# Combining the expert outputs of a two-layer block: four plain f32 products for eight in two parts

### What is the reference?

```python
def _moe(h, router_w, router_b, w_gate_up, b_gate_up, w_down, b_down):
    logits = t @ router_w + router_b
    top_val, top_idx = lax.top_k(logits, TOP_K)          # 4 of 32
    gates = jax.nn.softmax(top_val, axis=-1)
    ...
    gu = jnp.einsum('nrd,ndf->nrf', xb, w_gate_up[block_e]) + b_gate_up[block_e][:, None, :]
    gate = jnp.minimum(gu[..., :EXPERT_FF], SWIGLU_LIMIT)
    up = jnp.clip(gu[..., EXPERT_FF:], -SWIGLU_LIMIT, SWIGLU_LIMIT)
    act = (up + 1.0) * gate * jax.nn.sigmoid(SWIGLU_ALPHA * gate)
    y = jnp.einsum('nrf,nfd->nrd', act, w_down[block_e]) + b_down[block_e][:, None, :]
    ...
    out = jnp.einsum('tkd,tk->td', y_assign, gates.astype(y.dtype))
```

### What does the change do?

The scaled down product is kept once, as plain float32 (`y`). ScalarE writes its left 512 columns and VectorE its right 512, each straight from the bank of the down product, and neither waits for the other. In the last group of a layer VectorE writes the third quarter and ScalarE the fourth. `combine` multiplies `y` by `home` with both in float32: four products of 512 columns per group. The counters that the engines wait on follow. The same is done in the loop for left-over experts. The core of the diff:

```diff
-        y_hi = sb("down_part", D, dt=F32R)
+        y = sb("down_out", D)
-        home = sb("slot_home", SEQ, dt=F32R)
-        y_lo = [sb("down_rest_a", FF * 2, dt=F32R), y_lo1]
+        home = sb("slot_home", SEQ)
...
                 def combine_columns(h, c0, c1):
                     for t in range(TT):
-                        for part in (y_hi[:, h * 512 + c0:h * 512 + c1], y_lo[h][:, c0:c1]):
-                            mm = pe.matmul(bank[4 + 2 * t + h][:, c0:c1], home[:, t * P:t * P + P], part,
-                                           start=False, stop=False, skip_group_check=True)
+                        mm = pe.matmul(bank[4 + 2 * t + h][:, c0:c1], home[:, t * P:t * P + P],
+                                       y[:, h * 512 + c0:h * 512 + c1], start=False, stop=False, skip_group_check=True)
...
                         if last and h:
                             pe.wait_ge(*y_q.at(l, 1))
-                            pe.wait_ge(*ylo_q.at(l, 1))
                             combine_columns(1, 0, 256)
-                        pe.wait_ge(*y_rd.at(l, 2 * p.n + h + 1))
-                        pe.wait_ge(*ylo_ok.at(l, 2 * p.n + h + 1))
+                        pe.wait_ge(*(right_y if h else left_y).at(l, p.n + 1))
...
-                def down_rest(p):
-                    for h in range(2):
...
-                        dve.wait_ge(*y_rd.at(l, 2 * p.n + h + 1))
-                        dve.scalar_tensor_tensor(y_lo[h][:, :], bank[1 + h][:, :], gcol[:, 0:1], y_hi[:, h * 512:h * 512 + 512],
-                                                 ALU.mult, ALU.subtract).then_inc(ylo_ok.sem, 1)
+                def right_out(p):
+                    dve.wait_ge(*gc_ok.at(l, p.n + 1))
+                    dve.wait_ge(*acc_ps.at(l, p.n))
+                    if p.n < GROUPS - 1:
+                        dve.wait_ge(*dn_ps.at(l, 2 * p.n + 2))
+                        dve.tensor_scalar(y[:, 512:D], bank[2][:, :], gcol[:, 0:1], None, ALU.mult).then_inc(right_y.sem, 1)
+                    else:
+                        dve.wait_ge(*dn_q.at(l, 1))
+                        dve.tensor_scalar(y[:, 512:768], bank[2][:, 0:256], gcol[:, 0:1], None, ALU.mult).then_inc(y_q.sem, 1)
...
-                def down_out(p):
-                    for h in range(2):
...
-                        act.activation(y_hi[:, h * 512:h * 512 + 512], bank[1 + h][:, :], ACT.Copy, scale=gcol[:, 0:1]
-                                       ).then_inc(y_rd.sem, 1)
+                def left_out(p):
+                    act.wait_ge(*gc_ok.at(l, p.n + 1))
+                    act.wait_ge(*acc_ps.at(l, p.n))
+                    act.wait_ge(*dn_ps.at(l, 2 * p.n + 1))
+                    act.activation(y[:, 0:512], bank[1][:, :], ACT.Copy, scale=gcol[:, 0:1]).then_inc(left_y.sem, 1)
+                    if p.n == GROUPS - 1:
+                        act.wait_ge(*dn_ps.at(l, 2 * p.n + 2))
+                        act.activation(y[:, 768:D], bank[3][:, 0:256], ACT.Copy, scale=gcol[:, 0:1]).then_inc(right_y.sem, 1)
```

More of the change, by code:

```diff
@@ L152, in build @@
         sm = sb("selection", 2, TT, SEQ, dt=F32R)
-        y_lo1 = sb("down_rest_b", FF * 2, dt=F32R)
+        sb("mixing_only_b", FF * 2)
         tokens = sb("tokens", 4 * D)
@@ L158, in build @@
         xT_job = tokens[:, 2 * D:2 * D + KD * P].rearrange("p (k s) -> p k s", k=KD)
-        y_hi = sb("down_part", D, dt=F32R)
+        y = sb("down_out", D)
         gm = sb("gates_by_slot", 2, TT, SEQ)
         ag = sb("act_turned", 2, P)
-        home = sb("slot_home", SEQ, dt=F32R)
-        y_lo = [sb("down_rest_a", FF * 2, dt=F32R), y_lo1]
+        home = sb("slot_home", SEQ)
+        sb("mixing_only_c", FF * 2)
         units = sb("units", 4 * FF)
@@ L278, in build @@
         third_in = counter("last_group_down_third_quarters", 64)
-        dn_q, y_q, ylo_q = (counter("last_third_quarter_product", 1), counter("last_third_quarter_first_part", 1),
-                            counter("last_third_quarter_second_part", 1))
+        dn_q, y_q = counter("last_third_quarter_product", 1), counter("last_third_quarter_scaled", 1)
         ms_ok = counter("squares_summed", 5)
@@ L326, in build @@
         gc_ok, home_ok = counter("slot_gates", GROUPS, base=1), counter("slot_homes", GROUPS, base=1)
-        ylo_ok = counter("down_second_part", 2 * GROUPS, base=1)
-        dn_ps, y_rd = counter("down_product", 2 * GROUPS, base=1), counter("down_first_part", 2 * GROUPS, base=1)
+        dn_ps = counter("down_product", 2 * GROUPS, base=1)
+        left_y, right_y = counter("down_left_scaled", GROUPS, base=1), counter("down_right_scaled", GROUPS, base=1)
         acc_ps, x_ok = counter("combined", GROUPS, base=1), counter("x_added", 4, base=3)
@@ L337, in build @@
                                             counter("job_slot_homes", 1), counter("job_slot_gates", 1))
-        job_dn, job_hi, job_lo = (counter("job_down_product", 2, base=1), counter("job_down_first_part", 2),
-                                  counter("job_down_second_part", 2, base=1))
+        job_dn, job_left, job_right = (counter("job_down_product", 2, base=1), counter("job_left_scaled", 1),
+                                       counter("job_right_scaled", 1, base=1))
         job_acc = counter("job_combined", 1, base=1)
@@ L777, in gather @@
                     if b != 3 and par is not None:
-                        pe.wait_ge(*ylo_ok.at(l, 2))
+                        pe.wait_ge(*left_y.at(l, 1))
                     if b == 3 and par is not None:
@@ L830, in turn @@
                     pe.wait_ge(*gm_ok.at(l, p.batch + 1))
-                    pe.wait_ge(*y_rd.at(l, 2 * p.n))
-                    pe.wait_ge(*ylo_ok.at(l, 2 * p.n))
+                    pe.wait_ge(*left_y.at(l, p.n))
+                    pe.wait_ge(*right_y.at(l, p.n))
                     for f in range(2):
@@ L1009, in finish @@
                     pe.wait_ge(*job_step.at(n, 3))
-                    pe.wait_ge(*y_rd.at(l, 2 * GROUPS))
-                    pe.wait_ge(*ylo_ok.at(l, 2 * GROUPS))
-                    pe.wait_ge(*job_lo.at(n, 0))
+                    pe.wait_ge(*left_y.at(l, GROUPS))
+                    pe.wait_ge(*right_y.at(l, GROUPS))
+                    pe.wait_ge(*job_right.at(n, 0))
                     for f in range(2):
@@ L1027, in finish @@
                     for h in range(2):
[L1028 to L1033, removed]
+                        pe.wait_ge(*(job_right if h else job_left).at(n, 1))
+                        mm = combine_columns(h, 0, 512)
                         if h == 0:
@@ L1047, in _ @@
             dve.sem_inc(x_ok.sem, 3)
-            for c in (gu_rd, act_ok, home_ok, ylo_ok, job_step, job_lo):
+            for c in (gu_rd, act_ok, home_ok, right_y, job_step, job_right):
                 dve.sem_inc(c.sem, 1)
@@ L1489, in group_turn @@
                     if before:
-                        down_rest(before)
+                        right_out(before)
                     if p.n == 1:
@@ L1597, in finish @@
                     dve.tensor_scalar(home[:, :], bank[2][:, 0:SEQ], 0.0, None, ALU.is_gt).then_inc(job_home.sem, 1)
-                    for h in range(2):
-                        dve.wait_ge(*job_hi.at(n, h + 1))
-                        dve.scalar_tensor_tensor(y_lo[h][:, :], bank[1 + h][:, :], gcol[:, 0:1], y_hi[:, h * 512:h * 512 + 512],
-                                                 ALU.mult, ALU.subtract).then_inc(job_lo.sem, 1)
+                    dve.wait_ge(*job_gc.at(n, 1))
+                    dve.wait_ge(*job_dn.at(n, 2))
+                    dve.tensor_scalar(y[:, 512:D], bank[2][:, :], gcol[:, 0:1], None, ALU.mult).then_inc(job_right.sem, 1)
                 for p in group[GROUPS - 2:]:
@@ L1606, in _ @@
                     homes(p)
-                    down_rest(p)
+                    right_out(p)
                 def another_job(j):
@@ L1628, in _ @@
         def _(act):
-            for c in (ag_ok, gc_ok, y_rd):
+            for c in (ag_ok, gc_ok, left_y):
                 act.sem_inc(c.sem, 1)
@@ L1756, in turned_out @@
                     act.copy(ag[:, :, :], bank[1][:, 0:SEQ].rearrange("p (n s) -> p n s", n=2)).then_inc(ag_ok.sem, 1)
-                    act.wait_ge(*ylo_ok.at(l, 2 * p.n))
+                    act.wait_ge(*right_y.at(l, p.n))
                     act.wait_ge(*gc_ok.at(l, p.n))
@@ L1791, in group_turn @@
                     if before:
-                        down_out(before)
+                        left_out(before)
                     if p.n == 1:
@@ L1817, in finish @@
                     act.copy(ag[:, :, :], bank[1][:, 0:SEQ].rearrange("p (n s) -> p n s", n=2)).then_inc(job_ag.sem, 1)
-                    act.wait_ge(*ylo_ok.at(l, 2 * GROUPS))
+                    act.wait_ge(*right_y.at(l, GROUPS))
+                    act.wait_ge(*y_q.at(l, 1))
                     act.wait_ge(*gc_ok.at(l, GROUPS))
-                    act.wait_ge(*job_lo.at(n, 0))
```

(8 more changed lines are left out.)

### What did one profiled run look like?

How to read it: one execution, slowest core, us unless ns; L and a number is a source line. 1 busy time by engine, 2 the same in 40 slices (tenths; PEclk the granted TensorE clock), 3 DMA queues, 4 the chain that set the end, 5 groups by cost and what they waited for, 6 DMA issues and landing times.

```text
span 681.0 us, 9688 instructions
## 1 busy us (share of the span) xinstructions
PE 649.0 (95%) x3506; PEld 331.3 (49%) x3506; DVE 306.7 (45%) x797; ACT 164.5 (24%) x403; POOL 74.7 (11%) x102
## 2 busy tenths in 40 slices
PE   6999999999999999999699999999999999999984
PEld 3478454635445444444255855555544444444422
DVE  1357773744453332223152976556454233332313
ACT  2013452312221111113121054241211122221111
POOL 1045423000000000000010662220000000000000
PEclk9999999999999999999999999999999999999997
DMA  8991196289999999999999507933999999999994
GB/s 330 430 423 79 69 426 258 78 325 394 403 425 423 426 424 425 430 418 421 406 422 431 221 1 294 383 140 141 419 388 394 429 425 421 428 422 423 421 414 167
DMA packets 30082, 234.95 MB, mean 345 GB/s; under 512 B 3344, under 2 KB 3984, under 8 KB 8912
## 3 DMA queue, kind: packets, MB, share of 16 engines
q1 hardware_dynamic: 30032, 234.29, 83.8%
HBM read 233.23 MB, written 1.05 MB: 344 GB/s over the span
## 4 chain that ended last, share of the span: by engine, by line
PE 75%; DMA 14%; SPq 4%; DVE 4%; issue 2%; POOL 0%; DVEq 0%; ACT 0%; POOLq 0%
PE bank L820 22%; DMA ring<-experts 12%; PE bank L849 9%; PE bank L679 7%; PE bank L578 7%; PE bank L786 7%; PE bank L592 6%; PE bank L876 4%; PE bank L606 4%; SPq L432 2%; DMA ring<-w_in 2%; PE bank L834 1%; PE bank L858 1%; PE bank L807 1%; PE bank L527 1%
## 5 line engine op out<-in xcount | busy, mean ns | idle before, releaser
L820 PE MATMUL bank<-ring,tokens 128*64 128x512 f32 (+1 forms) x768 | 142.4, 595 | 0.0
L1469 DVE TENSOR_SCALAR slot_home<-bank 128x256 fp32r<-128x256 f32 x26 | 11.0, 424 | 157.0 <-PE bank L836 157.0
L820 PE MATMUL bank<-gate_up_slot,tokens 128*64 128x512 f32 (+1 forms) x160 | 71.0, 595 | 3.6 <-DMA ring<-experts 3.6
L820 PEld LDWEIGHTS bank<-ring,tokens 128*64 128x64 f32 (+1 forms) x768 | 41.2, 123 | 67.3 <-issue 67.2
L820 PE MATMUL bank<-slot,tokens 128*64 128x512 f32 (+1 forms) x160 | 71.1, 595 | 0.0
L849 PE MATMUL bank<-ring,act_turned 128*64 128x512 f32 (+1 forms) x352 | 65.7, 597 | 0.9 <-ACT act_turned L1756 0.9
L786 PE MATMUL bank<-selection,token_parts 128*128 128x256 f32 x448 | 65.9, 292 | 0.0
L786 PEld LDWEIGHTS bank<-selection,token_parts 128*128 128x128 f32 x448 | 56.6, 190 | 18.2 <-issue 18.0
L1756 ACT COPY act_turned<-bank 128x256 f32<-128x256 f32 x26 | 9.7, 372 | 226.0 <-PE bank L836 226.0
L679 PE MATMUL bank<-area,hT 128*128 128x512 f32 x128 | 59.7, 604 | 1.0 <-DVE x L1233 1.0
L578 PE MATMUL bank<-ring,hT 128*128 128x512 f32 x128 | 56.8, 600 | 1.6 <-DMA ring<-w_in 1.4
(11 more groups left out here) (276 smaller groups left out, 867.9 us busy)
## 6 DMA issues: line engine op xcount, KB each, us to landing
ring<-experts SPq DMA_DIRECT2D x80, 1024.0 KB, 15.5
ring<-experts SPq DMA_DIRECT2D x24, 2048.0 KB, 21.2
ring<-w_in SPq DMA_DIRECT2D x15, 1152.0 KB, 19.3
slot<-experts SPq DMA_DIRECT2D x16, 1024.0 KB, 17.8
gate_up_slot<-experts SPq DMA_DIRECT2D x6, 2048.0 KB, 19.7
slot<-experts SPq DMA_DIRECT2D x6, 2048.0 KB, 20.9
area<-w_out SPq DMA_DIRECT2D x2, 4096.0 KB, 32.0
hT<-experts SPq DMA_DIRECT2D x8, 1024.0 KB, 20.4
```

The lines of the kernel that those rows point to most:

```text
L820: mm = pe.matmul(bank[0][c:c + w, :], xT[:, p.par, k, p.off + c:p.off + c + w], up_w[slot_of(j)][:, k * 2 * FF:(k + 1) * 2 * FF], start=False,
L1469: dve.tensor_scalar(home[:, :], bank[2][:, 0:SEQ], 0.0, None, ALU.is_gt).then_inc(home_ok.sem, 1)
```

### What were the times without the change?

| | |
|---|---|
| median of three runs | 682.3 us |
| the profiled execution's own time | 682.82 us |
| span of its trace | 681.0 us |
| TensorE matmuls busy | 649.0 us (95%), 3506 instructions |
| VectorE busy | 306.7 us (45%), 797 instructions |
| ScalarE busy | 164.5 us (24%), 403 instructions |
| mean DMA rate | 345 GB/s, 234.95 MB |
| mean granted TensorE clock | 0.995 |
| chain that ended last | TensorE 75%, DMA 14%, SyncE queue 4%, VectorE 4% |

### Did it help?

The edit cost 4.5% of the run time.

The change makes the kernel slower: 713.5 us median against 683.0 us before (four runs each, run side by side), a ratio of 1.0447 with a 95% interval of 1.0428 to 1.0465. The profiled execution took 713.35 us and its trace spans 711.4 us, 30.4 us more than before.

A forecast was written before the change was run, and what follows sets the result against it. The prediction took the experts' weight transfers as the bound, so of 4.2 us gained on TensorE only about 0.8 us would show (0.4 us at the ends, 0.2 us per layer at the head): 681.5 us, range 679.6 to 683.4 us.

The forecast's parts named there:

- the 1.72 us of the sum: Combination of one group: four plain f32 products take 1.72 us against 1.84 us today, gaining about 0.12 us per group.
- Sixteen plain f32 products of 512 columns take 7.03 us ... some 0.43 us each.: Price of a plain f32 product in the combination: some 0.43 us each, less the tail of the last.
- The price of the old products: Combination before the change: eight products of one group take 1.84 us, 0.23 us each.
- The transfers set the end and TensorE has slack: Experts' stage: transfers run without gap at 421 to 425 GB/s; TensorE, almost full, waits 1.91 us late in the stage.
- 0.8 of 4.2 us: Of 4.2 us gained on TensorE, about 0.8 us shows: 0.4 behind the last transfer wait, 0.2 per layer at the head.
- The wait of the combination for VectorE: Group before the last: scaling side by side removes TensorE's 0.55 us wait for VectorE, about 1.1 us in both layers.
- The strongest way to the other side: Last group's products: TensorE, idle longer, gets half its clock, adding 1 to 2 us; ends near 683.2 us.
- the rivals: Half clock in the last group, near 683.2 us; or transfers not the limit, 678.1 us. Slower by over 0.2%: chance 0.18.

### Why was the prediction wrong?

The forecast was 681.5 us, slightly faster; the measured time is 713.5 us. The main cause is the price of a plain f32 product. **The four f32 products of a group take 3.44 us and not the 1.72 us of the sum, so TensorE works 1.60 us more per group than with the eight float32r ones (1.84 us), 41.6 us over 26 groups.** With the same kernel and float32r in both operands of the combination the four took 0.94 us and the kernel 678.6 us; sixteen float32r products in their place took 3.66 us and the kernel 717.8 us.

- *The step that failed: "Sixteen plain f32 products of 512 columns take 7.03 us ... some 0.43 us each."* The prediction took this price from one line of the trace before, of the out projection in plain f32: sixteen records in 7.03 us. They are eight products of 0.86 us each. The kernel before could have told it. Its out projection issues 32 products per layer (eight units of two and four units of four), 64 in all, and its group on the page has 128 records (x128 in the row below the list), while the 216 float32r products of the combination have 216 records. The same doubling shows in the total: TensorE has 3506 records before and after, although 108 products were dropped. The Trainium skill says it as well, in FP8 and Floating Point Precision, TensorE Precision Notes: true FP32 takes four passes through the array. This case agrees, with 0.86 us for a plain f32 product against 0.229 us for a float32r one, a factor of 3.8.
- *The price of the old products, 0.23 us each and 1.84 us for eight,* was right: the kernel with the new scaling and eight float32r products per group again took 1.85 us per group and 683.4 us in all, the time of before.
- *The transfers set the end and TensorE has slack* was right for the kernel before (421 to 425 GB/s without a gap). The prediction called TensorE almost full, but put no number on how much more work it could take. The Trainium skill (Perfetto Trace Analysis, Roofline) puts the aggregate of the 16 DMA engines, the bound for a core that runs alone, at some 435 GB/s; this case agrees: no slice on the pages of its six kernels (a fortieth of the span each) shows more than 437 GB/s. With 8.1 us more of TensorE work (f32 products in the left half alone) the time rose by about 1 us; with 40.1 us more (the change itself) the traced time rose by 30.4 us, since TensorE's idle time only gave 9.7 us. In the changed kernel the transfers fell from 420 to 312 GB/s late in the second layer (630 to 660 us), because TensorE freed the buffers too late: TensorE, which had waited for the transfers there, became the one that sets the pace. The other way the step was confirmed: with four float32r products per group, 0.90 us less each, the combinations were 23 us shorter, and 4.5 us came out, about a fifth, while TensorE's waits for weights rose from 6.1 to 18.6 us. The sum let 0.8 of 4.2 us come out, also a fifth.
- *The wait of the combination for VectorE, 0.55 us per layer, goes away:* it did. It is not in the changed kernel's list of what TensorE waited for, against 1.1 us in both layers before. Against 41.6 us of new work it does not show.
- *The strongest way to the other side* was sought in TensorE's clock, half of it in the last group's products. That is no cost of the change: the mean granted clock is 0.995 in both traces, and both show the lower clock for a few microseconds in the last group, behind TensorE's waits there (0.56 of full speed from 669 to 671 us before, 0.50 from 698 to 700 us after). A range of 4 us around a sum whose sign hung on one misread row was far too narrow; the way that came true, the row's count being twice the products', was not among the rivals.

The out projection's group on the page of the kernel before:

```profile
L679 PE MATMUL bank<-area,hT 128*128 128x512 f32 x128 | 59.7, 604 | 1.0 <-DVE x L1233 1.0
```

### What carries over to other kernels?

Before a product is priced from a trace, count the instructions that the code issues and the records that the trace shows for them; where the records are twice the products, a product costs two records' time. Merging float32r parts into one plain f32 product did not save TensorE time: one f32 product took as long as 3.8 float32r ones, so two float32r parts are half the price. Where transfers bound a kernel, read how much TensorE may grow from what it waits for the transfers (6.1 us here; 9.7 us of idle time went in all, and 22.3 us of other idle time stayed). Behind that, nearly every microsecond came out: 32.0 us more of TensorE work beyond the kernel with 8.1 us more cost 29.3 us.

### What did the runs show of the hardware that was not expected?

The 128x512 product took 0.229 us from start to start in float32r and 0.86 us in plain f32, with two records of 0.59 us and two weight loads of 0.19 us for each f32 one.

TensorE's granted clock fell behind a long wait. With four float32r products per group TensorE was idle for 45.1 us of the trace (32.0 before), and the mean granted clock was 0.981 (0.995 before). Its longest wait for weights, the first products behind it, and the stretches around them (timeline: start us, us, engine line, operation, idle before; stretches: us, then busy us and counts of PE, PEld, DVE, ACT, POOL, granted clock, DMA share, GB/s):

```profile
614.32 0.58 PE L806 MATMUL bank<-pp 96*128 96x512 bf16 x1 [6.66 <-DMA ring<-experts]
614.83 1.06 PE L819 MATMUL bank<-gate_up_slot,tokens 128*32 128x512 f32 x1
...
615.68 1.06 PE L819 MATMUL bank<-gate_up_slot,tokens 128*32 128x512 f32 x1
...
617.34 0.59 PE L819 MATMUL bank<-gate_up_slot,tokens 128*32 128x512 f32 x1
...
617.77 0.59 PE L819 MATMUL bank<-gate_up_slot,tokens 128*32 128x512 f32 x1
```

```profile
610.00:615.00 5.00, 0.68 (x5) 0.28 (x9) 0.00 (x0) 0.00 (x0) 0.00 (x0) 0.54 0.98 408
615.00:620.00 5.00, 5.00 (x40) 1.23 (x40) 0.00 (x0) 0.00 (x0) 0.00 (x0) 0.77 1.04 439
620.00:625.00 5.00, 5.00 (x46) 2.23 (x40) 1.28 (x4) 1.01 (x4) 0.00 (x0) 1.00 1.01 424
```

TensorE stood still for 6.66 us, and the clock from 610 to 615 us was 0.54 in the mean, close to the lower of its two levels, 1.2 and 2.4 GHz (0.5 and 1.0). The first products behind the wait start 0.85 us apart; from 617.34 us on, with the clock on its way to the 1.00 of the next stretch, they start 0.43 us apart. Products at the lower clock fill more time, which is why the busy time of that kernel is only 16.7 us below that of before (649.0 to 632.3) and not the 23 us of its shorter combinations; its gate and up products, those with weights in the ring, took 612 ns in the mean, against 595 before.

The kernel with eight float32r products and the new scaling had a spread that goes with the clock: its three fastest runs took 680.2 to 680.8 us at a clock of 0.993 to 1.000, its three slowest 686.1 to 687.4 us at 0.983 to 0.986. So its new scaling may well gain 2 us that the clock takes back; this was not tried by itself and stays open. The Trainium skill (TensorE: Matmul & The Clock Gate, What's actually happening) names the same two levels, the lower one for an idle engine; this case agrees, with 0.54 in the stretch of the long wait and 1.00 behind it.
